# Expert loop: which SBUF columns the stationary operands of put-back and turns are read from

### Which function is being tuned?

```
scores = sigmoid(x @ w_router);  top-8 of 64 experts per token (group-limited), weights combine[t, e]
for every expert e:
    hg = x @ w_gate[e]; hu = x @ w_up[e]            # 1024 -> 256, float32
    routed += (silu(hg) * hu * combine[:, e]) @ w_down[e]   # 256 -> 1024
```

### What does the change do?

`gout` and `ghid` are stored in another order of columns, so that the columns that TensorE takes as one stationary operand are neighbours. The two engines that write them do the reordering: the copies of the down product read PSUM with a step of 8 words and write eight runs of 64 neighbours, and the SwiGLU product reads as before and writes its results alternately into two halves of 128 columns. The values and the arithmetic are the same. No instruction is added, removed or moved on any engine; only access patterns differ. One line is inserted at the top, so that line numbers behind it are one higher.

```diff
-        gsil, ghid = me.take(DE), me.take(DE)
+        gsil, ghid = me.take(DE), me.take(2, P)
         ghT = me.take(2, P)
         gout = me.take(D)
+        gout_tiles = gout.rearrange("p (c d) -> p c d", c=DT)
...
-                                mm(psum[:, back_bank(c), 0:T], gout[:, c::DT], selT[(b + 3) % 4]).then_inc(S["cb_mm"], 1)
+                                mm(psum[:, back_bank(c), 0:T], gout_tiles[:, c], selT[(b + 3) % 4]).then_inc(S["cb_mm"], 1)
...
-                                last = tr(psum[:, 0, (2 + j) * P:(3 + j) * P], ghid[:, j::2])
+                                last = tr(psum[:, 0, (2 + j) * P:(3 + j) * P], ghid[:, j])
...
-                        mm(psum[:, back_bank(c), 0:T], gout[:, c::DT], selT[3]).then_inc(S["cb_mm"], 1)
+                        mm(psum[:, back_bank(c), 0:T], gout_tiles[:, c], selT[3]).then_inc(S["cb_mm"], 1)
...
-                            f(gout[:, 0:512], psum[:, 2, :], ACT.Copy).then_inc(S["os_a"], 1)
+                            f(gout_tiles[:, :, 0:64], psum[:, 2, :].rearrange("p (d c) -> p c d", c=DT), ACT.Copy).then_inc(S["os_a"], 1)
...
-                            V.scalar_tensor_tensor(ghid, gsil, wt[:, b:b + 1], psum[:, 1, 0:DE], ALU.mult, ALU.mult).then_inc(S["ghid"], 1)
+                            V.scalar_tensor_tensor(ghid.rearrange("p j f -> p f j"), gsil.rearrange("p (f j) -> p f j", j=2), wt[:, b:b + 1], psum[:, 1, 0:DE].rearrange("p (f j) -> p f j", j=2), ALU.mult, ALU.mult).then_inc(S["ghid"], 1)
...
-                            V.tensor_copy(gout[:, 512:D], psum[:, 3, :]).then_inc(S["os_b"], 1)
+                            V.tensor_copy(gout_tiles[:, :, 64:128], psum[:, 3, :].rearrange("p (d c) -> p c d", c=DT)).then_inc(S["os_b"], 1)
```

### Where does the old version spend its time?

The page is one execution under the profiler, slowest core; times in us unless marked ns, Lnnn a source line. Parts: engine busy times, 40 slices in busy tenths (PEclk is TensorE's granted clock), DMA queues, the critical chain, the costliest instruction groups (busy, mean ns, idle before and its releaser), DMA issues.

```text
span 1646.7 us, 29097 instructions
## 1 busy us (share of the span) xinstructions
PE 1533.0 (93%) x10971; PEld 1080.4 (66%) x10971; DVE 602.1 (37%) x1552; ACT 307.7 (19%) x609; POOL 116.6 (7%) x123
## 2 busy tenths in 40 slices
PE   5999878799999999999998799799999999999994
PEld 2667557586666666666766688676666666667662
DVE  2046554343333333333334222523333333333333
ACT  1012002321111111111111321321111111111112
POOL 0000260010000000000000000000000000000000
PEclk8999898989999999999999899799999999999997
DMA  9897873338999999999993631369999999999941
GB/s 386 334 367 293 292 254 127 159 121 350 399 396 404 412 400 401 410 407 398 394 400 147 260 129 69 108 236 411 394 407 406 408 411 401 409 403 407 394 180 27
DMA packets 81444, 523.21 MB, mean 318 GB/s; under 512 B 14298, under 2 KB 14426, under 8 KB 21104
## 3 DMA queue, kind: packets, MB, share of 16 engines
q1 hardware_dynamic: 68400, 495.12, 75.2%
q0 software_dynamic: 12992, 27.35, 4.9%
HBM read 537.18 MB, written 4.74 MB: 329 GB/s over the span
## 4 chain that ended last, share of the span: by engine, by line
PE 92%; DVE 3%; ACT 2%; issue 2%; DMA 1%; SPq 0%; POOL 0%; DVEq 0%; ACTq 0%
PE psum L643 85%; PE psum L646 7%; DMA ring<-in_w_mod 1%; ACT arena L1174 1%; ACT L1174 1%; DVE arena L1416 1%; DVE hT L1401 0%; ACT rstd L1174 0%; DVE hT L1407 0%; DVE hT L1408 0%; DVE xT L1421 0%; ACT ring L1174 0%; DVE arena L1646 0%; DVE ring L1436 0%; DVE arena L1770 0%
## 5 line engine op out<-in xcount | busy, mean ns | idle before, releaser
L643 PE MATMUL psum<-ring,arena 128*64 128x256 f32 (+2 forms) x5552 | 705.3, 410 | 2.3 <-ACT arena L1174 2.3
L643 PEld LDWEIGHTS psum<-ring,arena 128*64 128x64 f32 (+1 forms) x5552 | 369.3, 138 | 294.6 <-issue 158.7
L1174 ACT ACTIVATE arena<-psum 128x512 f32<-128x512 f32 (+4 forms) x468 | 216.4, 497 | 1064.6 <-PE psum L643 539.8
L643 PE MATMUL psum<-arena 128*128 128x264 f32 (+2 forms) x2096 | 321.8, 323 | 14.6 <-issue 12.2
L643 PEld LDWEIGHTS psum<-arena 128*128 128x128 f32 (+1 forms) x2096 | 298.1, 238 | 48.7 <-issue 46.2
L1743 DVE TENSOR_TENSOR arena<-arena,psum 128x264 f32<-128x264 f32 x528 | 224.7, 429 | 46.6 <-PE psum L643 26.6
L643 PE MATMUL psum<-hT,ring 128*128 128x264 f32 x928 | 218.6, 395 | 13.2 <-DVE hT L1401 11.4
L643 PEld LDWEIGHTS psum<-hT,ring 128*128 128x128 f32 x928 | 179.0, 195 | 55.3 <-issue 17.7
L1770 DVE COPY arena<-psum 128x512 f32<-128x512 f32 x64 | 44.3, 692 | 274.6 <-PE psum L643 274.6
L603 POOL DMA_INDIRECT arena<-h_rows,slot_idx x68 | 67.5, 993 | 996.6 <-DVE slot_idx L1732 939.9
L646 PEld LDWEIGHTS psum<-K,arena 128*128 128x128 f32 (+3 forms) x937 | 106.9, 147 | 35.8 <-issue 31.6
(11 more groups left out here) (189 smaller groups left out, 464.8 us busy)
## 6 DMA issues: line engine op xcount, KB each, us to landing
ring<-in_moe_w_gate SPq DMA_DIRECT2D x128, 1024.0 KB, 9.3
ring<-in_moe_w_up SPq DMA_DIRECT2D x128, 1024.0 KB, 10.7
ring<-in_moe_w_down SPq DMA_DIRECT2D x128, 1024.0 KB, 7.6
ring<-in_w_mod SPq DMA_DIRECT2D x48, 1024.0 KB, 8.9
ring<-in_ab_w_in SPq DMA_DIRECT2D x13, 1024.0 KB, 7.7
ring<-in_gm_w_in SPq DMA_DIRECT2D x8, 1024.0 KB, 6.9
ring<-in_ab_w_out SPq DMA_DIRECT2D x4, 1024.0 KB, 6.1
ring<-in_gm_w_out SPq DMA_DIRECT2D x4, 1024.0 KB, 4.8
```

The costliest lines, as they stand in the source:

```text
L643: return nc.tensor.matmul(out, lhsT, rhs, start=start, stop=stop)
L1174: return nc.scalar.activation(out, in_, func, **kw)
```

### How long did it take before?

| what | us |
|---|---|
| median of 3 runs | 1648.09 (1645.93 to 1649.53) |
| profiled execution, its own time | 1648.78 |
| its span, first to last instruction | 1646.7 |
| PE busy | 1533.0 (93% of the span) |
| DVE busy | 602.1 (37%) |
| ACT busy | 307.7 (19%) |

### What happened to the run time?

The edit saved 1.6% of the run time.

The changed kernel takes 1621.24 us (median of 4 runs, 1618.74 to 1622.25) against 1647.01 before on the same chips: ratio 0.984, 95% interval 0.9821 to 0.986, or 25.8 us less. Forecast were 1626 and 1619 to 1638. Its profiled execution took 1618.74 us with a span of 1616.7, 30.0 less; 3.4 of that lie ahead of the first pair's copy, where next to nothing was changed, and the two loops, first copy to last, went from 505.6 and 504.5 us to 492.8 and 492.0, that is 25.3 us less.

What follows compares the result with a forecast made beforehand. The prediction took TensorE alone to bound each pair in the expert loop. Put-back's 26.4 us, less 2.6 for the SwiGLU product and 1.0 for the copies, gave 22.8 us off 1648.78: 1626 us, range 1619 to 1638.

Steps and rivals of the forecast that it cites:

- Put-back: Row of 16 TensorE matmuls per pair: closer starts and shorter first open load save 0.40 us each, 66 x 0.40 = 26.4 us.
- not the step: Rival: put-back's pace comes from its waits and VectorE's additions, not the column step; time 1650 us, chance 0.06.
- Turn: Two loads of the SwiGLU rows go from step 2 to step 1: nothing taken, under 1 us at most.
- SwiGLU product: VectorE's alternating write grows from 0.48 to 0.73 us, delaying the first addition; 0.04 us paid per pair, 2.6 us.
- too slow: Rival: scattered SwiGLU write far dearer than ScalarE's, additions late in each pair; about 1671 us at 1.44 us length, chance 0.05.
- twice as dear: Rival: SwiGLU product's scattered write at its upper bound of 0.98 us; time 1643 us, chance 0.09.
- Copies of the down product: VectorE's and ScalarE's copies take 0.50 us more, covered in the loop; 1.0 us paid behind the last pairs.
- Transfers: Rival: weight transfers become the bound only if the rate falls to 400 GB/s; 1642 us, chance 0.04.

Runs made afterwards that it cites:

- Turn alone: The kernel before with only the SwiGLU rows (ghid) laid in two halves, down products as before: 1647.84 us, ratio 1.0002.
- put-back alone: The changed kernel with ghid written in order and read with a step of 2 as before; only down products in new order: 1622.38 us, ratio 0.9851.
- the step of 2: The changed kernel with down products stored so that the put-back's stationary columns lie 2 words apart: 1621.86 us, ratio 0.9851.
- the 64 columns: Put-back's moving operand and additions cut to 64 of 264 columns: kernel before 1699.74 us (ratio 1.0334), changed kernel 1584.75 us (0.9632).
- the extra products: The changed kernel with another SwiGLU product, written to a spare place, ahead of the real one: whole 1638.62 us (ratio 0.9948), half 1623.14 us (0.9855).
- the version with pairs of 15.56 us: The changed kernel with the selection matrix's transposes moved right ahead of the put-back, VectorE's reading of them behind the additions: 1601.55 us, ratio 0.971.

### Why was the prediction right, and where a size was off?

- **Put-back, 26.4 us: right.** 0.40 us a pair was forecast and 0.40 came. Turn alone and put-back alone show that it is this edit; the step of 2 and the 64 columns show that it is the loads' step. The rival "not the step" falls: two loads of 128 columns took 0.11 and 0.24 us of the stream. With it falls, for this case, the rule of the Trainium skill (TensorE: Matmul & The Clock Gate, "LDWEIGHTS (loading the stationary operand)") that prices a load by its columns alone.
- **Turn, nothing: right**, 1.0002 (0.999 to 1.0013).
- **SwiGLU product, 2.6 us forecast, nothing measured.** Two things were off, and either alone takes the term to nothing. The size: the product is 0.67 us long and not the 0.73 of ScalarE's row, that is 0.73 ns more for each element and not 0.98. With 0.67 the prediction's own sum ends the product at 1307.55, before the 1307.57 at which the addition could start. (With 0.73, too, its figures give 1307.61 - 1307.57 = 0.04 us of lateness and not 0.06, so 1.3 us and not 2.6.) The Trainium skill's price for hops (Vector Engine (DVE) Microarchitecture Reference, "Measured stream behaviour on trn2") had given 0.65 and comes nearer. The wait: the prediction let the addition start when the product's row ends, and the extra products show that it can start about 0.17 us sooner. The earlier trace rows had a sign of it: `choose` starts at 1300.06, 0.08 us before the row of the copy ahead of it ends, 1299.45 + 0.69. An estimate from this: the product's row could last about 0.84 us (0.67, and 0.17 on top) before the addition waits for it rather than for its matmul. The rivals "too slow" and "twice as dear" had the right place, as the extra products show; by the same estimate their prices were some 0.17 us a pair too high, but no run has a single product of their length.
- **Copies of the down product, 1.0 us behind the loops, nothing measured.** Both copies are as long as before, 692 and 595 ns, and TensorE's wait for VectorE's behind the last pair is 1.00 us, against 1.01. The row they were sized by was a write with a step; these read PSUM with a step and write runs of 64.
- **Transfers: right that they do not bind, but their lead was mis-sized.** It was to shrink by up to 11.5 us a layer at an unchanged 409 GB/s. The longest landing was 13.8 us in layer 0's loop (14.0 before) and 14.3 in layer 1's (13.0 before), and the rate did not stay: it was 416 GB/s over 1230 to 1330 us. Only in the version with pairs of 15.56 us, at 421 GB/s, did the lead shrink as forecast here, with landings of up to 22.6 us.

The sum was 22.8 us; without the two terms that came to nothing it would have been 26.4, and 25.8 was measured. Of the 4.8 us between forecast and measured time 3.0 lie there; the other 1.8 are the start, 1648.78 us of one execution where the median before is 1647.01.

### What carries over to other kernels?

Where a stream of matmuls runs slower than its moving columns explain, compare the load's length with that of the same shape elsewhere in the trace: here loads of columns 4 or 8 words apart took 322 and 333 ns, of neighbours or of step 2 188 and 195, and moving the reorder into a copy that had to be made anyway was free. Check what stands behind the longer write by when the next instruction starts, not by when the row ends. And before the next saving, look at the other resource's lead: each pair under about 15.9 us, the average where the changed kernel with 64 columns waited for weights, only uses up their head start.

### What was not expected?

- VectorE and ScalarE read 512 elements of PSUM with a step of 8 words, and wrote runs of 64, at the length of the plain copy (692 and 595 ns). VectorE's write that alternates between two halves cost 0.19 us in 256 elements.
- TensorE's clock followed what the put-back did: with 64 moving columns behind loads of step 8 it was granted half in part of most pairs (0.91 over 100 us of the loop), with 64 behind loads of neighbours it stayed at 1.00. Why was not tried further.
